# Convolution taps read from the PSUM bank instead of from an SBUF copy (hybrid decoder block, 8 cores)

**Profiler page.** The page is one execution under the profiler, slowest core; times in us unless marked ns, Lnnn a source line. Parts: engine busy times, 40 slices in busy tenths (PEclk is TensorE's granted clock), DMA queues, the critical chain, the costliest instruction groups (busy, mean ns, idle before and its releaser), DMA issues.

```text
span 1086.1 us, 16645 instructions; the slowest of 8 cores (1078.8 to 1086.1 us)
## 1 busy us (share of the span) xinstructions
PE 1010.3 (93%) x5213; PEld 480.8 (44%) x5308; DVE 511.7 (47%) x775; ACT 498.9 (46%) x807; POOL 467.7 (43%) x479
## 2 busy tenths in 40 slices
PE   4798868879999999999999999999999999999997
PEld 1343324434444445444444454444444454474456
DVE  2878959864565414236554143355651432440013
ACT  3778856685545524234455342344554333233211
POOL 1243225546439844215278532152686430426400
PEclk9989989999999999999999999999999999999999
DMA  8899979545969994385466844764676456659632
GB/s 179 234 237 171 206 152 136 129 154 137 178 125 169 169 225 122 142 284 169 110 138 143 183 116 167 253 194 109 152 154 158 116 158 228 125 109 181 148 99 78
DMA packets 25924, 174.78 MB, mean 161 GB/s; under 512 B 2896, under 2 KB 5072, under 8 KB 6992
## 3 DMA queue, kind: packets, MB, share of 16 engines
q0 software_dynamic: 8976, 73.93, 40.4%
q1 hardware_dynamic: 16000, 93.50, 25.3%
q10 hardware_dynamic: 864, 6.29, 1.4%
HBM read 229.28 MB, written 27.26 MB: 236 GB/s over the span
## 4 chain that ended last, share of the span: by engine, by line
PE 74%; DVE 7%; issue 6%; ACT 5%; DMA 2%; POOL 2%; another core or an unknown queue 2%; DVEq 0%; ACTq 0%; SPq 0%; POOLq 0%
PE psF L903 18%; PE psF L890 16%; PE psP L726 10%; PE psP L748 9%; PE psF L849 3%; PE psF L726 3%; PE psX L841 2%; PE psY L841 2%; DVE sb_R L1505 2%; DMA sb_wring<-wblk 2%; PE psF L748 2%; PE psS L716 1%; ACT L957 1%; PE psP L882 1%
## 5 line engine op out<-in xcount | busy, mean ns | idle before, releaser
L890 PE MATMUL psF<-sb_h,sb_wring 128*128 128x512 bf16 x965 | 220.3, 379 | 3.1 <-ACT sb_rl L1226 2.2
L903 PE MATMUL psF<-sb_hid,sb_wring 128*128 128x512 bf16 x901 | 206.2, 379 | 1.4
L1964 POOL TENSOR_TENSOR sb_hid<-sb_rl 128x512 bf16<-128x512 f32 x128 | 137.4, 1077 | 128.3 <-ACT sb_rl L1226 125.5
L726 PE MATMUL psP<-sb_h,sb_wring 128*128 128x512 bf16 x595 | 149.7, 389 | 16.5 <-DVE sb_h L1455 10.2
L748 PE MATMUL psP<-sb_wring,sb_h 128*128 128x512 bf16 x570 | 140.7, 386 | 13.1 <-DVE sb_q_r L1532 7.4
L890 PEld LDWEIGHTS psF<-sb_h,sb_wring 128*128 128x128 bf16 x976 | 95.0, 98 | 118.9 <-issue 5.3
L1226 ACT ACTIVATE sb_rl<-psF 128x512 f32<-128x512 f32 x124 | 73.6, 596 | 140.8 <-PE psF L890 107.9
L903 PEld LDWEIGHTS psF<-sb_hid,sb_wring 128*128 128x128 bf16 x928 | 88.4, 98 | 98.5
L726 PEld LDWEIGHTS psP<-sb_h,sb_wring 128*128 128x128 bf16 x608 | 59.8, 99 | 97.2 <-issue 33.6
L1619 DVE TENSOR_TENSOR sb_x<-psF,sb_x 128x512 f32<-128x512 f32 x53 | 36.5, 689 | 132.9 <-PE psF L903 119.9
L748 PEld LDWEIGHTS psP<-sb_wring,sb_h 128*128 128x128 bf16 x592 | 57.8, 99 | 83.0 <-issue 18.1
(11 more groups left out here) (225 smaller groups left out, 1463.7 us busy)
## 6 DMA issues: line engine op xcount, KB each, us to landing
sb_wring<-scr SPq DMA_DIRECT2D x67, 1024.0 KB, 7.0
sb_wring<-wblk POOLq DMA_DIRECT2D x52, 1024.0 KB, 9.8
scr<-wblk POOLq DMA_DIRECT2D x13, 1024.0 KB, 16.6
sb_x<-xt SPq DMA_DIRECT2D x10, 1024.0 KB, 16.1
outT<-sb_x ACTq DMA_DIRECT2D x6, 1024.0 KB, 7.6
scr<-sb_wring SPq DMA_DIRECT2D x5, 1024.0 KB, 27.8
sb_x<-xt POOLq DMA_DIRECT2D x2, 1280.0 KB, 9.1
sb_x<-xt SPq DMA_DIRECT2D x4, 512.0 KB, 7.3
```

Source lines behind the costliest of these rows:

```text
L726: ins = pe.matmul(out, lhsT=w3[:, c, cols], rhs=h1(st)[:, c, :], start=(c == 0), stop=(c == 7))
L890: ins = pe.matmul(out, lhsT=w3[:, c, (u % 4) * 128:(u % 4 + 1) * 128], rhs=H[1][:, c, :], start=(c == 0), stop=(c == 7))
L903: ins = pe.matmul(out, lhsT=w3[:, f, :], rhs=hid[:, f, :], start=(f == 0), stop=(f == 31))
L1964: p.tensor_tensor(out=hid[:, u, :], in0=rl[u % 2], in1=rl[u % 2], op=ALU.mult).then_inc(sems["p_hid"], 1)
```

**Timings so far.**

- median of 3 runs: 1087.45 us (1087.0 to 1087.68)
- profiled execution, slowest core: 1086.1 us span; cores 1078.8 to 1086.1 us
- TensorE busy: 1010.3 us (93%)
- VectorE busy: 511.7 us (47%)
- ScalarE busy: 498.9 us (46%)
- GpSimd busy: 467.7 us (43%)
- VectorE busy, 150 to 175 us: 24.61 of 25 us
- DMA share, 75 to 100 us and 100 to 125 us: 1.08, 1.06

**Computes.**

```python
h  = rmsnorm(x, norm1_g)                        # x: 4 x 4096 x 1024
xa, ga, q, k, v, gr, sa, sb = split(h @ w_in)   # 512 512 512 512 512 512 1024 1024
xa = causal_depthwise_conv(xa, conv_w, conv_b)  # width 4: y[t] = b + sum_k w[k] * xa[t - 3 + k]
ya = gelu(ga) * rg_lru(xa, ...)                 # gates from xa, then a scan over time
yb = silu(gr) * rmsnorm_heads(retention(rope(q), rope(k), v))   # chunks of 128
m  = sigmoid(sa) * (ya @ w_branch_a) + sigmoid(sb) * (yb @ w_branch_b)
x  = x + m @ w_out
x  = x + square(relu(rmsnorm(x, norm2_g) @ w_ff1)) @ w_ff2
return rmsnorm(x, norm_f_g)
```

**Patch.** In tiles 0 to 4 ScalarE no longer copies the whole xa bank. It copies its last three columns, to a `halo` (or in tile 4 to the edge of `xa_ext`, for tile 5), and writes the fourth tap as before. VectorE's three taps read the PSUM bank itself, each over the columns that lie inside the tile. The first three columns also need the tile before: two small operations per tile (`edges`) form those sums from the halo, and one add of three columns per block puts them in. The bank of xa is then given back by the last of VectorE's operations on it (`evicted`). GpSimd's edge copies go in these tiles. Tiles 5 to 7 are as they were.

```diff
@@ evicted
         if nm == "xa":
-            return "a_xa" if st > NST else "a_tap", n + 1
+            return ("a_xa", n + 1) if st > NST else ("d_cv", conv_done(n))
@@
-        return 3 * (n + 1) if n < 4 * NST + 4 else 12 * NST + 12 + 4 * (n - 4 * NST - 3)
+        return 3 * min(n + 1, 4) + 4 * max(n - 3, 0)
+
+    def shifted_halo(par):
+        h = halo[:, par]
+        return bass.AP(h.tensor, h.offset, [h.ap[0], (5, 4), (1, 3), (1, 3)])
@@ ScalarE, xa(st, j)
-                a.copy(out=xa_ext[j][:, 3:T + 3], in_=psum(("xa", st, j))).then_inc(sems["a_xa"], 1)
-                if st <= NST:
+                P = psum(("xa", st, j))
+                if st > NST:
...
+                    a.copy(out=xa_ext[j][:, 3:T + 3], in_=P).then_inc(sems["a_xa"], 1)
+                else:
+                    if 2 <= st < NST:
+                        q.wait_ge("d_eg", 2 * (st - 1))
+                    last3 = xa_ext[j][:, 0:3] if st == NST else halo[:, st % 2, j, 0:3]
+                    a.copy(out=last3, in_=P[:, T - 3:T]).then_inc(sems["a_xa"], 1)
...
-                    a.activation(out=xc4[j], in_=psum(("xa", st, j)), func=AF.Identity, bias=convb[:, j:j + 1],
+                    a.activation(out=xc4[j], in_=P, func=AF.Identity, bias=convb[:, j:j + 1],
                                  scale=convw[:, j, 3:4]).then_inc(sems["a_tap"], 1)
@@ VectorE, conv(st, j)
                 if st <= NST:
                     q.wait_ge("a_tap", n + 1)
-                    v.scalar_tensor_tensor(out=xc, in0=xa_ext[j][:, 0:T], scalar=convw[:, j, 0:1], in1=xc,
-                                           op0=ALU.mult, op1=ALU.add).then_inc(sems["d_cv"], 1)
+                    P = psum(("xa", st, j))
+                    for i, k in enumerate((2, 1, 0)):
+                        if i:
+                            q.wait_ge("d_cv", conv_done(n - 1) + i)
+                        v.scalar_tensor_tensor(out=xc[:, 3 - k:T], in0=P[:, 0:T - 3 + k], scalar=convw[:, j, k:k + 1],
+                                               in1=xc[:, 3 - k:T], op0=ALU.mult, op1=ALU.add).then_inc(sems["d_cv"], 1)
+                    if st > 0:
+                        q.wait_ge("d_cv", conv_done(n - 1) + 3)
+                        q.wait_ge("d_eg", 2 * st)
+                        v.tensor_tensor(out=xc[:, 0:3], in0=xc[:, 0:3], in1=edge[:, j, :],
+                                        op=ALU.add).then_inc(sems["d_cv"], 1)
+                    return
...
+            def edges(st):
+                q.wait_ge("a_xa", 4 * st)
+                q.wait_ge("d_zero", 2)
+                q.wait_ge("l_ca", 16)
+                v.tensor_tensor(out=edge_p, in0=shifted_halo((st - 1) % 2),
+                                in1=convw[:, :, 0:3].unsqueeze(2).broadcast_to([128, 4, 3, 3]),
+                                op=ALU.mult).then_inc(sems["d_eg"], 1)
+                q.wait_ge("d_eg", 2 * st - 1)
+                v.tensor_reduce(out=edge, in_=edge_p, op=ALU.add, axis=AX.X).then_inc(sems["d_eg"], 1)
@@ VectorE, prefix(st) (for st > 0) and first_main(st): ahead of conv(st, 0)
+                edges(st)
@@ GpSimd, conv_bf16(st, j)
-                if st < LAST:
+                if NST < st < LAST:
                     p.tensor_copy(out=xa_ext[j][:, 0:3], in_=xa_ext[j][:, T:T + 3]).then_inc(sems["p_h"], 1)
```

More of the change, by code:

```diff
@@ L284, in build_nc @@
     xa_ext = [sb(f"xa_ext{j}", [128, T + 3]) for j in range(4)]
+    halo = sb("halo", [128, 2, 4, 5])
+    edge_p = sb("edge_p", [128, 4, 3, 3])
+    edge = sb("edge", [128, 4, 3])
     rl = [sb(f"rl{i}", [128, T]) for i in range(2)]
@@ L599, in build_nc @@
                 "a_qt", "a_kt", "a_s2", "a_l2", "a_e2", "a_stb", "a_yb", "a_sa", "a_sb", "a_raw", "a_rl", "a_sp"]
-             + ["d_one", "d_zero", "d_par", "d_h", "d_v", "d_xf", "d_cv", "d_u", "d_sc", "d_hs", "d_flag", "d_r1", "d_rope", "d_gr",
+             + ["d_one", "d_zero", "d_eg", "d_par", "d_h", "d_v", "d_xf", "d_cv", "d_u", "d_sc", "d_hs", "d_flag", "d_r1", "d_rope", "d_gr",
                 "d_qd", "d_sct", "d_kv", "d_st", "d_rd", "d_t2", "d_pa", "d_pb", "d_wo", "d_f2"]
@@ L1036, in xa @@
                 q.wait_ge("pe_xa", n + 1)
[L1037 to L1042, removed]
-                a.copy(out=xa_ext[j][:, 3:T + 3], in_=psum(("xa", st, j))).then_inc(sems["a_xa"], 1)
-                if st <= NST:
+                P = psum(("xa", st, j))
+                if st > NST:
+                    if st == NST + 1:
+                        q.wait_ge("a_sb", 8)
+                    else:
+                        q.wait_ge("d_cv", conv_done(n - 4))
+                        q.wait_ge("p_h", n - 3 - 4 * (NST + 1))
+                    a.copy(out=xa_ext[j][:, 3:T + 3], in_=P).then_inc(sems["a_xa"], 1)
+                else:
+                    if 2 <= st < NST:
+                        q.wait_ge("d_eg", 2 * (st - 1))
+                    last3 = xa_ext[j][:, 0:3] if st == NST else halo[:, st % 2, j, 0:3]
+                    a.copy(out=last3, in_=P[:, T - 3:T]).then_inc(sems["a_xa"], 1)
                     if st > 0:
@@ L1198, in raw_gate @@
                 if nm == "sb":
-                    q.wait_ge("p_h", 4 * st + j + 1)
+                    pass
                 elif j < 2:
@@ L1467, in conv @@
                 q.wait_ge("a_xa", n + 1)
[L1468 to L1471, removed]
                 if st <= NST:
                     q.wait_ge("a_tap", n + 1)
-                    v.scalar_tensor_tensor(out=xc, in0=xa_ext[j][:, 0:T], scalar=convw[:, j, 0:1], in1=xc,
-                                           op0=ALU.mult, op1=ALU.add).then_inc(sems["d_cv"], 1)
-                else:
+                    P = psum(("xa", st, j))
[10 more added lines that the diff above has]
+                    return
+                else:
+                    if st > NST + 1:
+                        q.wait_ge("p_h", n - 3 - 4 * (NST + 1))
                     q.wait_ge("p_yb", 4 * (st - NST))
@@ L1481, in conv @@
                                     scalar2=convb[:, j:j + 1], op0=ALU.mult, op1=ALU.add).then_inc(sems["d_cv"], 1)
-                for k in range(1, 3 if st <= NST else 4):
+                for k in range(1, 4):
                     q.wait_ge("d_cv", conv_done(n - 1) + k)
@@ L1497, in scan @@
                 if st == 0:
-                    q.wait_ge("d_zero", 5)
+                    q.wait_ge("d_zero", 2)
                 elif st < NST:
@@ L1827, in _ @@
             v.memset(lnq, math.log(0.25)).then_inc(sems["d_one"], 1)
-            for j in range(4):
-                v.memset(xa_ext[j][:, 0:3], 0.0).then_inc(sems["d_zero"], 1)
+            v.memset(halo, 0.0).then_inc(sems["d_zero"], 1)
             v.memset(hstate, 0.0).then_inc(sems["d_zero"], 1)
```

**Predicted.** The prediction took TensorE, waiting in the first own tile for banks VectorE returns late, as the bound: prefix 0 to -1, first own tile +4 to +6.5, less 0.5 to 1 us, giving 1091.0 us, 8 times in 10 between 1086.5 and 1094.5.

**After the run.** New time over old: 1.0071, so slower.

The changed kernel took 1096.26 us (median) against 1087.68 us for the kernel before, measured beside it. Some runs on either side were disturbed and far slower, and they are left out of the ratio, which is 1.0071 with a 95% interval of 1.0058 to 1.0084: 7.7 us slower, between 6.3 and 9.1 us. The forecast was 1091.0 us with a range up to 1094.5 us. So the direction was right, and the forecast +3.5 us was about half of what came.

The account below looks back on a forecast made before the run.

Parts of the forecast that it names:

- Where the path lies: First own tile: TensorE has no notable idle; banks of blocks 2 and 3 are wanted before VectorE's taps end; second waits 4 to 6.5 us.
- The prefix: Four prefix tiles: VectorE's wait of up to 12.1 us for the rotation table mostly swallows changes; 0, at best 1 us gained.
- The sum of the first own tile: First own tile: +4 to +6.5 us, less 0.5 to 1 us won back; likeliest about +3.5 to +4 us.
- shorter ScalarE and VectorE work: First own tile: less work on these two engines wins back 0.5 to 1 us of the bank wait.
- the bank term: First own tile: xa banks given back late by VectorE's last tap make TensorE wait, +4 to +6.5 us.
- The way to a faster kernel: First own tile: unstretched PSUM taps, saved ScalarE copies and VectorE idle time absorb the delay; about 1085 us; over 0.2% faster: 0.13.

**Why the prediction had the direction right and the size wrong.**

**The main cause.** In the first own tile the products take four PSUM banks in turn, and TensorE runs without a gap. Before, ScalarE gave the bank of an xa block (one of the four convolution inputs) back as soon as it had read it twice. The change leaves it to the last of VectorE's operations on the block, and VectorE has rotations and the state start between the blocks. TensorE waited four times (0.62, 0.85, 0.32 and 2.64 us) where it had not waited before, and the product behind the last of these waits (gelu input 0, which takes block 3's bank) came 5.07 us later. From the product of xa block 2 to the first decayed q, the first step of the retention behind this stretch, it took 27.0 us instead of 21.9 us on the five cores that kept full clock. With the first own tile alone put back as it was, that distance was 21.9 us again and the kernel stood at 1.0003 of the one before (0.9994 to 1.0013). With every PSUM tap kept, but block 3 in an idle bank and the turn of the banks moved up by one, it was 22.5 us and the ratio 1.0015, against 1.0071 for the change. So the hold of the banks is the cause. The taps and the small operations count only as far as they lengthen that hold.

**Where the path lies: held.** The prediction said that banks 2 and 3 would be wanted before VectorE was done, and that the wait for the second would cost 4 to 6.5 us in the first own tile. The product that wants it (gelu input 0) came 5.07 us later.

**The prefix: held.** It was counted as 0 to 1 us of gain. With only the prefix changed the ratio was 1.0003, its interval from 0.7 us gained to 1.4 us lost. In the changed kernel VectorE still waited up to 10.3 us for the rotation table there (12.1 us before).

**The sum of the first own tile: the step that failed.** The prediction took 4 us for the wait and then took off 0.5 to 1 us for shorter ScalarE and VectorE work, which gave +3.5 to +4 us. Both terms were off. First, the two edge operations were thought of only in the prefix. In the first own tile they stand ahead of the first tap, which began 1.29 us after the start of xa block 2, where it had been 0.61 us. With its add a block took 2.7 to 2.8 us and not 2.6. So block 3 was done 15.3 us after the start of xa block 2, 0.9 us later than the prediction's 183.9 us means (183.9 - 169.46 = 14.4). That is still earlier than the 16.8 us of before (186.3 - 169.46). Second, nothing was won back where it was looked for: the taps now set when TensorE may go on, and TensorE had no slack. The 5.07 us at gelu input 0 were the same 5.07 us at the first decayed q. Later, up to the first branch product, the shortest core won 0.3 us (58.1 us against 58.4 us). VectorE's idle time, which was to absorb some of the delay, grew with it: the wait for the next k product was new, 3.94 us, and the one for ScalarE's copy went from 2.44 to 4.19 us.

**Half clock: a term that was left out.** After the wait of 2.6 us cores 1, 5 and 6 ran at the lower level (1.2 GHz) for some time, and were 1.5 to 1.7 us later than the other five. With 11 unused products in the wait no core lost this time, but the kernel's ratio (1.0063, interval 1.0048 to 1.0079) cannot be told from the change's 1.0071. How much of it reaches the slowest core is a matter of luck, since such losses come without the change too. From the first branch product to the first up-projection product, three cores of eight took 53.6 to 53.8 us instead of 52.0 to 52.1 us, in the kernel before (cores 0, 6 and 7) and in the changed one (3, 5 and 6) alike, and those cores had a granted clock of 0.97 instead of 1.00 between 240 and 306 us. Core 6, the slowest in the profile of the changed kernel, lost time at both places. TensorE: Matmul & The Clock Gate of the Trainium skill says in "A second HAM failure mode: psum-queue depth-cycling" that short idle times between groups of products, when they are frequent enough, make the engine go to and fro between its two clock levels. The trace agrees on three of the eight cores, with 0.51 of full clock behind the gap on core 6, and does not on the other five, with 1.00 on core 0 behind a gap of the same length.

**Late starts of VectorE: another term left out.** From the first up-projection product to the last start of a branch product, all eight cores took 637.8 us before and 638.6 or 638.7 us after, though the operations there are the same. On one core of each kernel (core 2: before, then after), a gate operation of VectorE in a later tile, the product of TensorE that waits for it, and VectorE's last eight operations read:

```profile
593.52 0.69 DVE L1569 SCALAR_TENSOR_TENSOR sb_sgr<-sb_sgr,psP 128x512 f32<-128x512 f32 x1 [4.90 <-ACT sb_sgr L1138]
594.35 1.89 PE L748 MATMUL psP<-sb_wring,sb_h 128*128 128x512 bf16 x8 [0.58 <-DVE sb_sgr L1569]
1077.21 3.26 DVE L1643 SCALAR_TENSOR_TENSOR sb_x<-sb_x,sb_ca,sb_rstd 128x256 f32<-128x256 f32 x8 [2.10 <-ACT sb_rstd L1015]
```

```profile
599.50 1.31 DVE L1602 SCALAR_TENSOR_TENSOR sb_sgr<-sb_sgr,psP 128x512 f32<-128x512 f32 x2 [5.25 <-ACT sb_sgr L1152]
600.33 1.89 PE L756 MATMUL psP<-sb_wring,sb_h 128*128 128x512 bf16 x8 [0.93 <-DVE sb_sgr L1602]
1084.05 3.26 DVE L1676 SCALAR_TENSOR_TENSOR sb_x<-sb_x,sb_ca,sb_rstd 128x256 f32<-128x256 f32 x8 [2.47 <-ACT sb_rstd L1023]
```

Each wait is 0.35 to 0.37 us longer, and so is one in VectorE's work on the branch products (2.12 us before, 2.47 us after). In all three VectorE starts 0.40 us after its semaphore is released, where it is 0.045 us as a rule. Counted through VectorE's trace (operations and waits), such late starts stand only at every 128th entry, in all six kernels and on all cores. The change makes this list 24 entries longer (1605 instead of 1581), and so the late starts fall on other operations. Three of those now hold up the work. Two account for most of the 0.85 us in the later tiles; the third makes the stretch behind the last branch product 0.4 us longer (143.7 to 144.1 us, median of the cores). With the first own tile put back the list has 1597 entries: the late starts fall at other places again, the later tiles cost 0.7 us more than before, and the last wait is 2.10 us again. What happens at the 128th entry is not shown.

Together: 5.07 us for the banks, 0.6 us of half clock on the average core and 1.7 us on one that has it, 0.85 and 0.4 us of late starts, less 0.3 us won back, makes 6.6 to 7.7 us. The measured 7.7 us (6.3 to 9.1) agrees. The range ended at 1094.5 us because it held the bank term alone.

**The way to a faster kernel was half right.** The prediction's strongest way to the other side was that taps from PSUM would escape the stretching seen on some old taps. They did: none of them took more than 751 ns on any core. It did not help, because a faster VectorE list that holds the banks is still slower for TensorE than a ScalarE copy that frees them at once.

**What to carry to other kernels.**

Reading an operand where it lies in PSUM saves the copy and keeps the bank. Where banks go round in turn and TensorE has no gap, take for each bank the time at which its last reader will be done in that reader's own order of work, and compare it with the time at which the next product wants the bank. A copy by an engine with time to spare is then cheap. If the reader must be slow, give the last-read block a bank outside the turn. Here that took back 2.8 of 5.07 us, and 4.5 us when the other banks were also handed on without a gap. Where TensorE is the path, a new wait can cost more than its length: here one of 2.6 us cost 1.5 to 1.7 us more on three of the eight cores.

**What the runs showed of the hardware.**

**Two SBUF inputs against one, with GpSimd at work.** This view is of one line's instructions on core 0 (duration as least, median and largest ns): VectorE's taps and GpSimd's casts of the result, first before and then after.

```profile
L1484 DVE SCALAR_TENSOR_TENSOR sb_hid<-sb_xa_ext,sb_ca,sb_hid x40: 750/753/1573, 27.8 to 185.7; 128x512 f32<-128x512 f32 x40
...
L1872 POOL CAST sb_hid<-sb_hid x20: 609/936/1087, 29.6 to 186.6; 128x512 bf16<-128x512 f32 x20
```

```profile
L1488 DVE SCALAR_TENSOR_TENSOR sb_hid<-psF,sb_ca,sb_hid x30: 741/748/750, 29.2 to 184.5; 128x511 f32<-128x511 f32 x10, 128x510 f32<-128x510 f32 x10, 128x509 f32<-128x509 f32 x10
...
L1907 POOL CAST sb_hid<-sb_hid x20: 603/613/615, 29.4 to 185.7; 128x512 bf16<-128x512 f32 x20
```

Alone, a tap takes 750 ns from SBUF and 748 ns from PSUM. Beside GpSimd the SBUF form went up to 1573 ns and the cast to 1087 ns; with the tap's first input in PSUM neither was stretched once (750 and 615 ns at most), although many of these taps ran beside a GpSimd operation too. SBUF — State Buffer of the Trainium skill says in "Who interferes with whom" that a VectorE instruction with two SBUF inputs contends with a GpSimd instruction that reads SBUF, and one with at most one SBUF input does not, outside VectorE's two-port modes. The traces agree, in both directions.
